# Reordering the last two experts of a mixture-of-experts loop, with filler products in the last expert's waits

## The edit

For experts 14 and 15 alone the order becomes: the turn of 14, the gate product of 15, the down product of 14, the up product of 15, the turn of 15, the down product of 15. The units of down 14 and up 15 change places in the order of loads and splits, and ScalarE and VectorE follow. Three filler products, whose results are not used, stand between the up product and the turn of expert 15, five between that turn and its down product; they write the bank of the gate product, which has been read by then. The loop over the experts before is as it was.

```diff
--- before.py
+++ after.py
@@ -526,11 +526,13 @@
                 wait_place(sp, l, s, i)
                 issue(s, raw_unit(s).rearrange("p (t h) n -> p t (h n)", t=src.shape[1]), src)
 
+            def gate_or_up(l, s, w, e, i=0):
+                for k in range(2):
+                    load_expert(l, s + k, w[l, e, k * HALF:(k + 1) * HALF, :].rearrange("(t p) n -> p t n", t=4), i)
+
             def gate_up(l, s, e, i=0):
-                for w in (w_gate, w_up):
-                    for k in range(2):
-                        load_expert(l, s, w[l, e, k * HALF:(k + 1) * HALF, :].rearrange("(t p) n -> p t n", t=4), i)
-                        s += 1
+                gate_or_up(l, s, w_gate, e, i)
+                gate_or_up(l, s + 2, w_up, e, i)
 
             def down(l, s, e, i=0):
                 for j in range(2):
@@ -563,8 +565,9 @@
                     for c in range(2):
                         gate_up(l, SO_BODY + EXPERT_UNITS * c, 2 * i + (1 + c), i)
                         down(l, SO_BODY + EXPERT_UNITS * c + 4, 2 * i + c, i)
-                gate_up(l, SO_LAST, NE - 1)
-                down(l, SO_LAST + 4, NE - 2)
+                gate_or_up(l, SO_LAST, w_gate, NE - 1)
+                down(l, SO_LAST + 2, NE - 2)
+                gate_or_up(l, SO_LAST + 4, w_up, NE - 1)
                 down(l, SO_LAST + 6, NE - 1)
 
                 def block_units(e, b, ran):
@@ -1036,9 +1039,15 @@
                         s = SO_BODY + EXPERT_UNITS * (c - 1)
                         round_of(i, c, s)
                         round_end(i, c, s)
-                round_of(0, NE - 1, SO_LAST)
-                expert_rows_out(0, NE - 2)
-                hidden_hi(0, NE - 1)
+                last = NE - 1
+                hidden_hi(0, last - 1)
+                split_hi(act, l, SO_LAST + 4, after="half")
+                split_hi(act, l, SO_LAST + 5, after="gate", c=last)
+                gate(0, last)
+                split_hi(act, l, SO_LAST + 6, after="half")
+                expert_rows_out(0, last - 1)
+                split_hi(act, l, SO_LAST + 7, after="down1", c=last - 1)
+                hidden_hi(0, last)
                 def block_act(e, b, ran):
                     def hi(dst, src, after):
                         act.wait_ge(ov_pe, ran * PE_STEPS + after)
@@ -1065,7 +1074,7 @@
                 def next_split(s):
 
                     if s % 2:
-                        wait_filled(act, "down1", l, 0, NE - 2 + s // 2)
+                        wait_filled(act, ("up", "down1")[s // 2], l, 0, NE - 1)
                     else:
                         wait_half(act, l, UNITS - RB + s)
                     split_hi(act, l + 1, s)
@@ -1677,7 +1686,12 @@
                         rows_lo(i, c + 1)
                         split_lo(dve, l, s + 8, i)
                         split_lo(dve, l, s + 9, i)
-                round_of(0, NE - 1, SO_LAST)
+                hidden_lo(0, NE - 2)
+                split_lo(dve, l, SO_LAST + 4)
+                split_lo(dve, l, SO_LAST + 5)
+                split_lo(dve, l, SO_LAST + 6)
+                split_lo(dve, l, SO_LAST + 7)
+                hidden_out(0, NE - 1)
                 hidden_lo(0, NE - 1)
 
 
@@ -2149,9 +2163,19 @@
                         round_of(i, c, s)
                         rows_turn(i, c + 1)
                         down(s + 4, i, c - 1)
-                round_of(0, NE - 1, SO_LAST)
-                down(SO_LAST + 4, 0, NE - 2)
+                def fill_products(n):
+
+                    wait_read(pe, "gate", l, 0, NE - 1)
+                    for _ in range(n):
+                        pe.matmul(bank_of("gate")[:, :], xe_hi[:, 0, P:2 * P], xe_hi[:, 0:2, :], start=True, stop=True)
+
+                hidden_turn(0, NE - 2)
+                wide("gate", SO_LAST, 0, NE - 1)
+                down(SO_LAST + 2, 0, NE - 2)
+                wide("up", SO_LAST + 4, 0, NE - 1)
+                fill_products(3)
                 hidden_turn(0, NE - 1)
+                fill_products(5)
                 down(SO_LAST + 6, 0, NE - 1)
 
                 def block_pe(e, b, ran):
```

## What the kernel has to compute

```python
def grouped_moe(x, w_router, router_bias, wg, wu, wd):
    ...
    combine = jnp.einsum('tk,tke->te', w, jax.nn.one_hot(idx, N_EXPERTS, dtype=jnp.float32)).astype(x.dtype)
    y = jnp.zeros_like(xt)
    for e in range(N_EXPERTS):
        h = jax.nn.silu(xt @ wg[e]) * (xt @ wu[e])
        y = y + combine[:, e:e + 1] * (h @ wd[e])
    return y.reshape(shp)
...
        x = layer_norm(ALPHA * x + jnp.einsum('bse,ed->bsd', mixed, w_o[l]), ln1_g[l], ln1_b[l])
        y = grouped_moe(x, w_router, router_bias, w_gate[l], w_up[l], w_down[l])
        return layer_norm(ALPHA * x + y, ln2_g[l], ln2_b[l])
```

## The kernel as it stood

| | |
|---|---|
| median of 3 runs | 1139.84 us (1139.54 to 1142.76) |
| profiled execution, its time and span | 1145.91 us, 1144.3 us |
| TensorE busy | 1036.6 us (91%) |
| VectorE busy | 893.3 us (78%) |
| ScalarE busy | 717.2 us (63%) |
| chain that ended last | TensorE 48%, DMA 25%, VectorE 10% |

### Profiler output for the unedited kernel

One profiled execution on the slowest core, in us unless ns is written; L12 is line 12 of the kernel. 1 busy time (PEld: TensorE's weight loads), 2 busy tenths in 40 slices (PEclk: granted clock), 3 DMA queues, 4 the chain that ended last, 5 costly groups with the idle time before them and its releaser, 6 DMA issues.

```text
span 1144.3 us, 16849 instructions
## 1 busy us (share of the span) xinstructions
PE 1036.6 (91%) x5403; PEld 869.4 (76%) x5403; DVE 893.3 (78%) x1148; ACT 717.2 (63%) x887; POOL 200.5 (18%) x162
## 2 busy tenths in 40 slices
PE   5999999969989999999499999997899999999950
PEld 4988888867878888877378878886787888878840
DVE  2696685589978988898768858737997988898957
ACT  2424774357868877787633366825577788777842
POOL 3000001016422102210020000100372311231100
PEclk9999899979999999999799999999899999999985
DMA  9523021339999999998654212120899999999934
GB/s 320 159 86 111 19 74 46 111 108 315 363 368 385 388 375 377 389 368 342 203 185 143 73 55 93 46 93 37 284 311 380 382 379 392 376 383 386 361 119 165
DMA packets 117061, 273.27 MB, mean 239 GB/s; under 512 B 10304, under 2 KB 13344, under 8 KB 116992
## 3 DMA queue, kind: packets, MB, share of 16 engines
q1 hardware_dynamic: 101232, 236.80, 57.5%
q0 software_dynamic: 14464, 33.01, 8.4%
q10 hardware_dynamic: 1296, 2.62, 0.6%
HBM read 262.02 MB, written 25.22 MB: 251 GB/s over the span
## 4 chain that ended last, share of the span: by engine, by line
PE 48%; DMA 25%; DVE 10%; issue 6%; ACT 5%; POOL 3%; DVEq 3%; SPq 0%; POOLq 0%; ACTq 0%
DMA raw_far<-in_w_gate 17%; PE bankA L1812 8%; PE bankB L1812 7%; PE bankA L2104 6%; PE bankB L2104 4%; DVE w_lo L453 3%; PE bankC L2127 3%; PE bankC L1812 3%; PE bankD L2127 3%; POOL slot_rows L727 3%; PE bankD L1812 3%; PE bankG L1892 3%; ACT w_hi L447 3%; PE bankE L1800 2%; DMA mask<-in_c_mask 2%
## 5 line engine op out<-in xcount | busy, mean ns | idle before, releaser
L453 DVE TENSOR_TENSOR w_lo<-raw,w_hi 128x2048 fp32r<-128x2048 f32 (+1 forms) x152 | 340.5, 2260 | 55.0 <-ACT w_hi L447 52.4
L447 ACT ACTIVATE w_hi<-raw 128x2048 fp32r<-128x2048 f32 (+1 forms) x152 | 287.2, 1894 | 119.1 <-PE bankC L1812 40.9
L453 DVE TENSOR_TENSOR w_lo<-raw_far,w_hi 128x2048 fp32r<-128x2048 f32 x64 | 146.4, 2287 | 16.9 <-ACT w_hi L447 16.9
L447 ACT ACTIVATE w_hi<-raw_far 128x2048 fp32r<-128x2048 f32 x64 | 122.9, 1920 | 48.7 <-DMA raw_far<-in_w_gate 24.1
L2104 PE MATMUL bankA<-w_hi,xe_hi 128*128 128x512 f32 x256 | 101.1, 395 | 4.0 <-DVE xe_lo L468 3.6
L2104 PE MATMUL bankB<-w_hi,xe_hi 128*128 128x512 f32 x256 | 102.7, 401 | 0.6 <-DVE w_lo L453 0.6
L2104 PE MATMUL bankB<-w_hi,xe_lo 128*128 128x512 f32 x256 | 100.1, 391 | 0.0
L2104 PE MATMUL bankA<-w_hi,xe_lo 128*128 128x512 f32 x256 | 99.9, 390 | 0.0
L2104 PE MATMUL bankB<-w_lo,xe_hi 128*128 128x512 f32 x256 | 99.9, 390 | 0.0
L2104 PE MATMUL bankA<-w_lo,xe_hi 128*128 128x512 f32 x256 | 99.7, 390 | 0.0
L707 POOL DMA_INDIRECT y_rows<-expert_out,idx x32 | 54.7, 1710 | 183.4 <-ACT expert_out L1008 175.6
(11 more groups left out here) (430 smaller groups left out, 2439.1 us busy)
## 6 DMA issues: line engine op xcount, KB each, us to landing
raw<-in_w_up SPq DMA_DIRECT2D x64, 1024.0 KB, 12.0
raw_far<-in_w_gate SPq DMA_DIRECT2D x60, 1024.0 KB, 13.4
raw<-in_w_down SPq DMA_DIRECT2D x60, 1024.0 KB, 12.6
raw<-in_w_in SPq DMA_DIRECT2D x12, 1024.0 KB, 7.8
raw<-in_w_o SPq DMA_DIRECT2D x8, 1024.0 KB, 5.4
x_rows<-x POOLq DMA_DIRECT2D x10, 512.0 KB, 3.1
raw<-in_w_gate SPq DMA_DIRECT2D x4, 1024.0 KB, 8.3
raw_far<-in_w_down SPq DMA_DIRECT2D x4, 1024.0 KB, 12.3
```

Source lines behind the costliest of these rows:

```text
L447: act.activation(w_hi[:, s % RB, :, 0:n], raw_unit(s)[:, :, 0:n], ACT.Copy).then_inc(hi_done, 1)
L453: dve.tensor_tensor(w_lo[:, s % RB, :, 0:n], raw_unit(s)[:, :, 0:n], w_hi[:, s % RB, :, 0:n].bitcast(F32), ALU.subtract).then_inc(lo_done, 1)
```

## A guess before measuring

Expert 15's scatter, shared with first-output loads, was taken to bound each layer's end. Gains less a net cost of 0.7 us a layer summed to 4.4 us (layer 1) and 2.7 (layer 0), about 7: 1132.8 us, range 1130.3 to 1137.5.

## Measured

Run time stayed within half a per cent, down by 0.42%.

| | before | after |
|---|---|---|
| median | 1142.84 us (20 runs) | 1139.94 us (20 runs) |
| ratio to before, 95% interval | | 0.9958 [0.9938, 0.9978] |
| profiled execution, its time and span | as above | 1136.58 us, 1135.1 us |

By the ratio the change makes the kernel faster by 0.42%, about 4.8 us (2.5 to 7.1 by the interval); the two medians themselves differ by 2.9 us, which lies inside that interval. One of the 20 runs of the changed kernel was in a slow state (3656.05 us) and is not in the ratio. The time of 1139.94 us lies above the range that was given. The kernel before, run 20 times, has a median 3.0 us above that of its first three runs.

The account below looks back on a forecast made before the run.

Parts of the forecast that it names:

- The main mechanism: At each layer's end, expert 15's scatter shares time with 2.3 MB of loads; sending expert 14's rows about 5.5 us earlier separates them.
- Why the time ends there: At each layer's end, expert 15's rows are scattered to DRAM and the second outputs, read back, start the last normalisation.
- The scatter was long because of the loads: Half of expert 15's scatter (8.74 us in layer 1, 7.35 in layer 0) is time shared with first-output loads.
- The rival: Expert 15's scatter length is its own, not the loads'; with its second half, it would end slower, 1143 us; slower 0.06.
- The rival's second half: Up or down 14 also waits for splits now in another order, 1 us a layer; part of the slower case, 0.06.
- The level: The time of the kernel before from which the gain was taken: 1139.84 us, giving the forecast of 1132.8 us.
- The scatter's new length: Expert 15's scatter at each layer's end takes about 3.6 us: 5.1 us less in layer 1, 3.75 in layer 0.
- that step: Expert 14's scatter ends near 1096.2 and the first outputs' loads near 1102.5, before expert 15's scatter starts.
- idle DMA engines: Where expert 14's rows now go out, one up product earlier, the DMA engines are idle, with a share of 0.01.
- TensorE's longer wait: Ahead of expert 15's turn, the gate-up product (0.68 us) and a handover (about 0.25) stand open: 0.9 us more a layer.
- a quicker start of the down product: Fill products may give back the 0.27 us by which expert 15's first six down products were slow (1.65 against 1.38).
- The addition of the first outputs: In layer 0 this addition may take another 0.3 us of the gain.

Follow-up runs that it names:

- run 20: Not a label but part of "run 20 times": the unchanged kernel before, measured 20 times, median 1142.84 us.

## Looking back

### Why the prediction was wrong in size and right in direction

The main cause of the measured gain is that the loads of the first outputs (2.3 MB) no longer run beside expert 15's scatter, but for a tail of them in layer 0. With these loads alone put back to where they were, and everything else of the change kept, the scatter went from 4.63 and 4.19 us to 8.72 and 9.80 us, and the ratio to the kernel before from 0.9958 [0.9938, 0.9978] to 1.0046 [1.0025, 1.0068].

The main mechanism was right; the sizes were not. The result lies 7.1 us above the forecast of 1132.8: 3.0 us of that is the time of the kernel before that the gain was taken from, 1.9 us are terms of the sum (a gain of about 7 us forecast, 5.2 us in the traces), and the other 2.3 us are not explained.

- **Why the time ends there.** Expert 15's scatter and the loads that wait for it stand at the end of each layer with no other work to cover them; this was right. The chain of waits after the change still runs through the same pieces, and the read-back of the second outputs takes about 4.5 us as before.
- **The scatter was long because of the loads.** This was right. The rival, that its length is its own, falls: in the old order, with the loads moved behind it, the scatter took 3.87 and 3.22 us instead of 7.35 and 8.74. In that old kernel SyncE's queue moved 1.70 and 1.66 MB while the scatter ran; after the change 0.36 MB and nothing. The Trainium skill, "DMA: Bandwidth & Descriptors", section "Issuing engines are not separate DMA queues", says that transfers started by different engines end up on the same 16 DMA engines and interleave. The traces agree: scatter and loads have different queues and issuers, and in the old order the scatter is 3.5 and 5.5 us longer beside the loads. The rival's second half, a wait of the up or down product for splits in another order, did not occur either: from the end of expert 13's down product TensorE took 16.8 us for the turn of expert 14, its down product and the gate and up products of expert 15, in both kernels and both layers.
- **The level, the largest miss.** The prediction took its gain from 1139.84 us, the median of three runs of the kernel before; over 20 runs that kernel has 1142.84, 3.0 us more. Set against the level of 20 runs, the range of 1130.3 to 1137.5 would have reached to 1140.5. It was built around the sum of terms and left no room for this, though the profiled execution of the kernel before had taken 1145.91 us.
- **The scatter's new length, a term too good.** The forecast was 3.6 us in both layers, with the first outputs' loads done before the scatter starts; measured were 4.63 and 4.19, which is 1.6 us of gain that did not come. In layer 0 that step failed, for two reasons.

  First, the prediction gave these loads 6.3 us from asking to landing (1096.2 to 1102.5 in its own times); in the changed kernel they took about 11 us in both layers (540.79 to 551.8 and 1090.56 to 1101.5). Asked for 10.7 us ahead of the scatter, in layer 1, they only just cleared it; asked for 7.6 us ahead, in layer 0, they did not.

  Second, the prediction read idle DMA engines where expert 14's scatter goes from layer 1 alone (a DMA share of 0.01). The stretch of the old kernel that answers to it in layer 0 has a share of 0.67 (from:to, length, busy us of the engines, granted clock, DMA share, GB/s):

```profile
536.05:541.51 5.46, 5.46 (x26) 4.47 (x26) 4.36 (x3) 2.52 (x2) 0.00 (x0) 1.00 0.67 229
```

  There expert 14's earlier scatter meets the weight loads of the next layer and takes 6.4 us, so the first outputs are asked for only 6.6 us after it was issued, and their tail runs beside expert 15's scatter. The DMA traffic of the changed kernel while expert 15's scatter runs in layer 0 (queue, kind: packets, MB, share of 16 engines; q1 is SyncE's queue, q0 GpSimd's):

```profile
q1 hardware_dynamic: 117, 0.36, 33.3%
q0 software_dynamic: 144, 0.21, 11.7%
```

  and while expert 14's runs there, with the issue's time to landing last:

```profile
q1 hardware_dynamic: 890, 1.03, 38.6%
q0 software_dynamic: 144, 0.39, 12.9%
...
y_rows<-expert_out,idx POOLq DMA_INDIRECT x1, 6.4
```

  In layer 1 no packet of SyncE's queue runs beside expert 15's scatter, and it still took 4.19 us, where it took 3.22 us in the old order with the loads behind it and 3.27 us in the changed kernel without its filler products. What makes that difference stays open.
- **TensorE's longer wait, a term too small.** The prediction charged 0.9 us a layer for the gate-up product that now lies open ahead of the turn, and took back 0.27 us for a quicker start of the down product. The wait grew by 1.03 us, from 2.05 to 3.08, and nothing came back: the first six down products took 1.65 us in the old kernel and in the changed one. The trace of the old kernel had shown a granted clock of 1.00 in that down product, so the slow start there was not the clock's, and filler products did not cure it (columns as above):

```profile
1098.80:1104.50 5.70, 5.70 (x24) 4.39 (x24) 1.45 (x8) 0.60 (x1) 0.36 (x1) 1.00 0.52 155
```

- **The addition of the first outputs** was charged 0.3 us in layer 0. It cost nothing: the second outputs landed at 557.81 us and their addition began at 557.95.

By the terms, the forecast gain of about 7 us becomes 2.72 + 4.55 - 2 x 1.03 = 5.2 us, and the two stretches of the traces are 5.2 us shorter. That agrees with the ratio's 4.8 us (2.5 to 7.1). From the level of 20 runs it would give 1137.6 us; the median of 1139.94 is 2.3 us above that, within what the ratio's interval allows (1135.8 to 1140.3) and not explained further.

The fillers' real effect was not in the prediction. Without them the granted clock fell to 0.50, the lower of the two levels (1.2 GHz), in one layer of two, after a wait of 3.08 us in which TensorE had only done four transposes, and the down product lost 1.5 us; in the other layer, after 3.07 us, it stayed at 1.00. With them it stayed at 1.00 in that wait and that down product in both layers, in the changed kernel and in the one with the loads put back. That is one trace of each kernel. The Trainium skill, "TensorE: Matmul & The Clock Gate", section "What's actually happening", says that recent activity sets the clock and that the point of the switch varies with where the work happens to fall; two waits of one length with two outcomes agree with that.

### What to carry to other kernels

When the last transfer of a stage is slow, look at what else is in flight beside it before taking its length as its own; moving other traffic ahead of it can pay though no engine does less work. Moving work forward moves its transfers too, so ask what they will meet at the new place. And a gain of half a per cent has to be set against a level of many runs: cut the two traces at common points and compare only the stretches that the change touches.

### What the runs showed of the hardware that was not expected

- The same code took between 517.75 and 524.69 us to reach the end of expert 13's down product in layer 0, in the traces of two kernels that do not differ up to there (the kernel before, and the same with the loads of the first outputs held back behind the scatter). That is more than the whole effect of the change.
- A scatter of the same 144 packets (0.40 MB) took 3.22 us alone and 9.80 us beside 1.49 MB of loads from another queue; at full clock, the first six products after a wait took 1.65 us against 1.36 to 1.38 for the next six, with filler products ahead of them or without.
